# Moving eight weight splits from VectorE to GpSimd, and TensorE's scan products behind its filler products

**Trace summary.** How to read it: one execution, slowest core, us unless ns; L and a number is a source line. 1 busy time by engine, 2 the same in 40 slices (tenths; PEclk the granted TensorE clock), 3 DMA queues, 4 the chain that set the end, 5 groups by cost and what they waited for, 6 DMA issues and landing times.

```text
span 1267.0 us, 15300 instructions
## 1 busy us (share of the span) xinstructions
PE 1227.4 (97%) x5681; PEld 992.3 (78%) x5681; DVE 590.4 (47%) x846; ACT 480.8 (38%) x698; POOL 512.4 (40%) x289
## 2 busy tenths in 40 slices
PE   7999979999999999999999998999999999999997
PEld 6876737788888888888877777887888888888886
DVE  5686965235544444100264586973444444440003
ACT  6232644434333333222355644343343333332122
POOL 3631111345443444444583232226344444344442
PEclk8998978999999999999999999999999999999999
DMA  5420110123323232222313111122232323322211
GB/s 172 133 100 5 62 34 31 36 100 100 99 86 105 74 102 97 100 99 99 100 58 118 50 52 34 34 67 67 67 121 78 101 98 99 116 100 100 100 67 66
DMA packets 84598, 105.39 MB, mean 83 GB/s; under 512 B 2019, under 2 KB 77130, under 8 KB 84554
## 3 DMA queue, kind: packets, MB, share of 16 engines
q1 hardware_dynamic: 84394, 104.53, 24.9%
q10 hardware_dynamic: 160, 0.26, 0.1%
HBM read 102.43 MB, written 2.10 MB: 82 GB/s over the span
## 4 chain that ended last, share of the span: by engine, by line
PE 80%; DVE 6%; issue 5%; POOL 4%; ACT 3%; DMA 1%; SPq 0%; POOLq 0%; ACTq 0%; DVEq 0%
PE ps L1491 16%; PE ps L1492 15%; PE ps L1493 15%; PE ps L1788 9%; PE ps L1793 9%; PE ps L1575 4%; PE ps L1969 3%; POOL w_lo L426 3%; PE ps L1922 2%; DVE cy L1055 2%; PE ps L1617 1%; PE ps L1592 1%; DVE sp_lo L1090 1%; PE ps L1602 1%; DVE zl L1086 1%
## 5 line engine op out<-in xcount | busy, mean ns | idle before, releaser
L426 POOL TENSOR_TENSOR w_lo<-w_raw,w_hi 128x1024 fp32r<-128x1024 f32 x180 | 433.5, 2411 | 616.6 <-ACT w_hi L549 615.5
L1491 PE MATMUL ps<-h_hi,w_hi 128*128 128x512 f32 x936 | 371.3, 397 | 3.2 <-POOL w_lo L426 1.8
L1492 PE MATMUL ps<-h_lo,w_hi 128*128 128x512 f32 x936 | 365.4, 390 | 0.0
L1493 PE MATMUL ps<-h_hi,w_lo 128*128 128x512 f32 x936 | 365.1, 390 | 0.0
L549 ACT ACTIVATE w_hi<-w_raw 128x1024 fp32r<-128x1024 f32 x190 | 200.0, 1055 | 328.1 <-PE ps L1493 145.4
L1491 PEld LDWEIGHTS ps<-h_hi,w_hi 128*128 128x128 f32 x936 | 176.4, 188 | 44.9 <-issue 5.6
L1493 PEld LDWEIGHTS ps<-h_hi,w_lo 128*128 128x128 f32 x936 | 176.2, 188 | 37.3
L1492 PEld LDWEIGHTS ps<-h_lo,w_hi 128*128 128x128 f32 x936 | 176.4, 189 | 35.3 <-issue 0.5
L1181 DVE TENSOR_TENSOR ps<-ps,rbs 128x512 f32<-128x512 f32 x88 | 61.5, 699 | 172.0 <-PE ps L1493 171.6
L726 ACT ACTIVATE cv<-ps,par 128x512 f32<-128x512 f32 x44 | 34.3, 780 | 183.9 <-DVE ps L1181 161.9
L1147 DVE TENSOR_TENSOR xT<-xT,ps 128x512 f32<-128x512 f32 x24 | 16.3, 684 | 154.9 <-PE ps L1793 106.7
(11 more groups left out here) (276 smaller groups left out, 1701.2 us busy)
## 6 DMA issues: line engine op xcount, KB each, us to landing
w_raw<-in_w_up SPq DMA_DIRECT2D x33, 1024.0 KB, 5.1
w_raw<-in_w_down SPq DMA_DIRECT2D x22, 1024.0 KB, 4.8
w_raw<-in_w_in SPq DMA_DIRECT2D x21, 1024.0 KB, 5.2
w_raw<-in_w_gate SPq DMA_DIRECT2D x11, 1024.0 KB, 5.1
w_raw<-in_w_out SPq DMA_DIRECT2D x8, 1024.0 KB, 4.9
xtok<-in_x SPq DMA_DIRECT2D x4, 512.0 KB, 5.3
out_dram<-obuf SPq DMA_DIRECT2D x8, 256.0 KB, 2.1
sq<-in_final_norm_w SPq DMA_DIRECT2D x1, 512.0 KB, 5.9
```

The costliest lines, as they stand in the source:

```text
L426: pool.tensor_tensor(unit_view(w_lo, at, down), unit_raw(at, down), unit_view(w_hi, at, down).bitcast(F32), ALU.subtract).then_inc(s_lo, 1)
L1491: pe.matmul(ps[:, bank, :], whi, hi, start=first, stop=False, skip_group_check=True)
L1492: pe.matmul(ps[:, bank, :], whi, lo, start=False, stop=False, skip_group_check=True)
L1493: mm = pe.matmul(ps[:, bank, :], wlo, hi, start=False, stop=last, skip_group_check=True)
```

**Timings so far.**

- median of the runs: 1268.36 us (1267.31 to 1268.72)
- the profiled execution's own time: 1268.72 us
- its span in the profile: 1267.0 us
- TensorE busy (matmuls): 1227.4 us, 97%
- VectorE, ScalarE, GpSimd busy: 590.4, 480.8 and 512.4 us
- granted TensorE clock, mean of the span: 0.982
- stage of the 32 steps (`level(0)` to the last `level`): 739.2 to 847.2 us
- one `lead` on ScalarE (mean): 1.055 us
- one `rest` on GpSimd (mean) / on VectorE in this stage (median): 2.411 us / 1.213 us

**Task.**

```python
def second_block(x, ...):
    u = rmsnorm(h, norm_mix_w[l])
    proj = u @ w_in[l]
    hq, hf, hi, hg, att = jnp.split(proj, [...], axis=-1)
    f = lb + (1.0 - lb) * jax.nn.sigmoid(hf)
    log_f, k_hg, q_hg, v_hg = jnp.log(f), 1.0 - f, hq * HG_DK ** -0.5, hi      # 4 heads of 128
    o_hg = hgrn2_chunkwise(q_hg, k_hg, v_hg, log_f)                            # gated linear attention
    o_hg = rmsnorm(o_hg, hg_norm_w[l]) * jax.nn.silu(hg)
    o_att = sliding_window_attention_with_sinks(aq, ak, av, sinks[l])
    h = h + jnp.concatenate([o_hg, o_att], axis=-1) @ w_out[l]
    ...

def hgrn2_chunkwise(q, k, v, log_f):
    # S_t = diag(f_t) S_{t-1} + k_t v_t^T,  o_t = S_t^T q_t
    ...
    b = jnp.cumsum(gi, axis=2)
    decay = jnp.exp(jnp.where(causal, b_t - b_s, -jnp.inf))
    scores = jnp.einsum('bhtk,bhsk,bhtsk->bhts', qi, ki, decay)
    ...
```

**Change tried.** Eight `rest` instructions (units `U_IN2+18` to `+21` and `U_OUT2` to `+3`) move from VectorE (`OWN_REST`, one after each third step or so) to GpSimd: four in a row at step 8, ahead of that engine's product of step 9, the others one each behind steps 13, 18, 23 and 28. On ScalarE the four `lead` of `U_IN2+18` to `+21` stand together at step 7 where they had been at steps 7, 9, 11 and 13, and the `lead` of unit `U_IN2+17` stands behind the `take` of its step, not ahead of it. On TensorE `level(0)` and `level(8)` had been ahead of the filler of their step, and `sliding_outputs(7)` ahead of `fill(0)`; now each step is fill, after, between, level, and `sliding_outputs(7)` comes behind `fill(0)`.

```diff
--- before.py
+++ after.py
@@ -47,9 +47,6 @@
 FILL = (1, 3, 5, 7, 12, 17, 22, 27)
 FILL_K = (4, 4) * 4 + (2, 2, 1, 2, 1) * 4
 STATS = (0, 1, 4, 11, 14)
-GATE_LEAD = (7, 9, 11, 13)
-OWN_REST = {9: U_IN2 + 18, 12: U_IN2 + 19, 16: U_IN2 + 20, 20: U_IN2 + 21,
-            22: U_OUT2, 24: U_OUT2 + 1, 28: U_OUT2 + 2, 32: U_OUT2 + 3}
 
 
 
@@ -519,6 +516,10 @@
                     inverse_root(3 + i // 8)
                 if i % 8:
                     times_queries(i)
+                if i == 8:
+                    rests(U_IN2 + 18, 4)
+                if i - 1 in FILL[4:]:
+                    rests(U_OUT2 + FILL[4:].index(i - 1), 1)
             inverse_root(7)
             projected(3, U_OUT2 + 4)
             inverse_root(8)
@@ -830,14 +831,11 @@
                     o_hi(n - 1)
                 if n < 7:
                     exponentials(n + 1)
-                if n == 7:
-                    lead(U_IN2 + 10 + n)
                 if n < 4:
                     take(6 + n, kk[:, n, :], ps[:, n, :])
                 else:
                     take(6 + n, qq[:, n - 4, :], ps[:, n - 4, :], scale=float(P) ** -0.5)
-                if n < 7:
-                    lead(U_IN2 + 10 + n)
+                lead(U_IN2 + 10 + n)
                 for half in range(1 if n < 2 else 0, 2):
                     act.wait_ge(s_tr, n + 1)
                     if n >= 2:
@@ -899,11 +897,11 @@
                     elif t == 3:
                         act.wait_ge(s_used, U_IN2 + 18)
                         act.activation(vh[:, t, :], ps[:, t, :], ACT.Copy).then_inc(s_take2, 1)
+                        for c in range(4):
+                            lead(U_IN2 + 18 + c)
                     else:
                         take(14 + t, aq[:, t - 4, :], ps[:, t - 4, :])
                         lead(U_OUT2 + t - 4)
-                if i in GATE_LEAD:
-                    lead(U_IN2 + 18 + GATE_LEAD.index(i))
             copy_between(3)
             act.wait_ge(s_take2, 22)
             for j in range(4):
@@ -1392,8 +1390,6 @@
                     times_keys(i - 1)
                 if i >= 2:
                     collect(i - 2)
-                if i in OWN_REST:
-                    rest(OWN_REST[i])
                 if i < 32:
                     if i % 8 == 0:
                         decays(i // 8)
@@ -1998,18 +1994,15 @@
                     for k in ks:
                         unit_mms(t - 4, at, k, k == 0, k == KD - 1, used=(k == KD - 1))
 
-            level(0)
-            sliding_outputs(7)
             for i in range(32):
-                if i == 8:
-                    level(i)
                 fill(i)
+                if i == 0:
+                    sliding_outputs(7)
                 if i >= 8:
                     after(i - 8)
                 if i % 8 == 7:
                     between(i // 8)
-                if i % 8 or i > 8:
-                    level(i)
+                level(i)
 
 
             attention_part(2)
```

**After the run.** The kernel now needs 1.1% more time.

The kernel after takes 1282.56 us (1280.19 to 1285.58) beside 1268.54 us for the kernel before on the same chip: a ratio of 1.0109, 95% interval 1.0089 to 1.0129. It is slower, by 14 us, and outside the range forecast. The profiled execution has a span of 1281.5 us.

The account below looks back on a forecast made before the run. TensorE was taken as nearly always busy in this stage, so only its few gaps count: +2.5 +3 -5.5 -1 +1 = 0, giving 1268.3 us, between 1264.5 and 1271.8.

Parts of the forecast that it names:

- the start: Start of the stage on TensorE: nothing to do until the rest for fill 0 comes; costs about 2.5 us, plus 1 us for clock.
- step 8: Four rests on GpSimd, some 9.4 us, stand ahead of its product for level 9, which comes about 3 us later.
- the stall of step 12: GpSimd's early rests start the load of w_out about 8 us sooner, so TensorE's stall goes: about 5.5 us back.
- later steps, VectorE rid of rests: Later small gaps in the stage: VectorE, rid of eight rests, may give 1 us more.
- The strongest way to the other side: Gaps at the start and at step 8 each bring a low clock, 1.7 us each; the time is 1271.5 us.

**Why the prediction was wrong.**

The forecast was no change (1268.3 us, 1264.5 to 1271.8); measured were 1282.56 us beside 1268.54. The stage, the 32 steps of the linear attention's scores, grew by 11.9 us; each step has TensorE's filler products and its scan products (a level). Two causes stand behind the loss, each shown by a run with one part of the change alone. TensorE's new order alone, with the one ScalarE copy that stands later, made the stage 8.3 us longer (1276.42 us in all). The eight subtractions and their ScalarE copies moved alone made it 7.3 us longer (1277.53 us); they overlap in part at step 8. Of the second part, 4.5 us of the stage went when the subtractions on GpSimd were replaced by fills of the same length that read nothing (1270.71 us).

Held against the terms of the forecast, the stage after the change shows:

| term | forecast, us | measured in the stage, us |
|---|---|---|
| the start, with 1 us for the clock | +3.5 | +5.7 |
| step 8, up to level 9 | +3 | +4.3 |
| the stall of step 12 (level 9 to the end of step 15) | -5.5 | -1.4 |
| later steps, VectorE rid of rests | -1 | +3.3 |

**VectorE, rid of eight rests (subtractions), gives 1 us more.** This step failed most plainly: the sum took 1 us off for the steps behind step 15, and they cost 3.3 us. A subtraction took 1.2 us on VectorE and takes 2.4 us on GpSimd, and while GpSimd does it, VectorE's operations with two inputs in SBUF are held up: operations of 0.42 us took 2.6 us, and products of 0.28 us took 2.46. VectorE lost eight instructions, and its busy time went from 590.4 to 591.4 us. With fills in place of the subtractions it was 579.4 us, and that is the 11 us that the move seemed to promise. The Trainium skill, page SBUF — State Buffer, section Who interferes with whom, has this rule: a VectorE instruction with two SBUF inputs contends with a GpSimd instruction that reads SBUF, not with one that only writes it. The trace agrees: 5.21 us for three products beside the subtractions, 0.70 us beside the fills. The profile before had a sign of it, too: VectorE's rests took 1.20 to 1.68 us, the longer ones beside a GpSimd product.

**Four rests in a row on GpSimd at step 8 make level 9 about 3 us late.** The mechanism, GpSimd's own product waiting in line, is real: with fills in place of the subtractions level 9 was 3.0 us late and waited for that product. But it was not the whole. With the subtractions VectorE was later still than GpSimd (the wait of level 9 ends at VectorE's product with the keys), 4.3 us in all. TensorE's new order by itself lost 2.5 us here, waiting for the first rest and at a low clock behind the wait. The low clock behind the gap ahead of level 9 cost another 2.9 us, which the sum had left out. To spread the four rests over four steps gained nothing (1277.04 against 1277.53 us), since each of the three that were moved held up VectorE in its new place.

**The stall of step 12 goes, and about 5.5 us come back.** In the kernel before, ScalarE waited there for the load of w_out, and TensorE stood idle for 3.95 us and then lost 1.7 us to a low clock. That stall did go: the load was on chip well before ScalarE's copy needed it, and no TensorE wait for it is left. But the load started only 2.4 us earlier, counted from the last transposes, and not the 8 us of the forecast; and the new gap of 3.32 us ahead of level 9 brought a granted clock of 0.65 over 8.2 us, 2.9 us lost. From level 9 to the products at the end of step 15 only 1.4 us came back. A stall taken away behind a new one is not 5.5 us won.

**The start costs about 2.5 us, and 1 us for the clock.** Mis-sized: it cost 5.7 us by level 1. The 3.05 us gap, with the first filler products waiting for their weights, was foreseen. Two things behind it were not priced or not rightly: the clock fell inside those products (matmuls of 0.63 us in place of 0.40), which cost 1.6 us where the forecast had 1. And the last output of the sliding window attention stands at the head of ScalarE's and VectorE's lines: VectorE sat idle for 9.26 us until it came (3.39 before), so all exponents began late and level 1 waited another 1.5 us, a wait that the forecast did not have. With that output alone put back ahead of the filler, the profile shows the clock kept at 1.00 and level 1 1.3 us late, not 5.7; the time fell by 2.2 us to 1280.38, which is within the noise of the two.

**Nothing was put on the later rests.** The steps with them added 3.3 us (from the end of step 15 to the end of step 31), most of it at step 29, where the last rest stood ahead of GpSimd's inverse root and VectorE waited 3.28 us for it. Here either way of standing costs the same: with the rest behind the root, it held up VectorE's next operation for 2.56 us, and the time stayed (1277.41 us). With fills in place of the subtraction, ahead of the root, VectorE waited for the root as well and the gap was 3.40 us, so there the line on GpSimd is enough.

**The strongest way to the other side** named the low clock behind the new gaps and gave 1271.5 us. The direction was right and the size was not: it left out VectorE, and the wait of level 1 behind the late output.

What stays open: why the clock fell behind some gaps and not others. Ahead of level 29 a gap of 3.36 us left it at 1.00 over the 8.4 us behind it in the whole change, and one of 3.40 us brought 0.80 over the 8.7 us behind it when the rests were moved alone. About 2 us of the 14 are also not placed in the stage; the part ahead of it, unchanged, varies by 5.8 us between profiles.

**What to carry to other kernels.**

Before work is moved from VectorE to GpSimd, ask what VectorE will do meanwhile. Here that was operations with two inputs in SBUF: the move gave VectorE nothing and cost the difference in speed, and the trace showed it as operations of a fixed shape whose longest time is about that of the other engine's instruction. When an instruction changes place in one engine's order, follow its result into the other engines' orders: what stands first in line there holds up everything behind it. Work that fills a wait, like a level or an output ahead of a filler whose weights are not yet there, cost nothing in its place, and more than itself when it moved: the gap (3.05 us), and the clock behind it (1.6 us).

**What the runs showed of the hardware.**

- VectorE gets in between GpSimd's instructions: beside four subtractions in a row (9.46 us), three products took 5.24 us together, 0.49, 2.43 and 2.46 us. The two long ones took about one subtraction each, and none waited for the whole row.
- An operation with one tensor input and a scalar for each partition can be held up as well: one of 128x128 took 2.39 us beside a subtraction (0.28 us usual), and three took 0.9 to 1.1 us beside fills of 0.95 us, which read nothing. So the hold-up is not a matter of two tensor inputs alone.
